# Conformer, gMLP and conv-FFN block on eight cores: convolution regrouped from four phases to eight, and parts of the order of work moved

### What does this kernel compute?

```python
y  = rms_norm(h, g1);  z = y @ w_in + b_in          # 1024 -> value | gate | u | v, 512 each
A  = silu(layer_norm(dwconv31(value * sigmoid(gate))))            # 512 channels
Bm = gelu(u) * (W_tril @ layer_norm(gelu(v)) + b_s)               # per 128-token block, 8 heads
h  = h + concat[A, Bm] @ w_out
up = dwconv3(rms_norm(h, g2) @ w_up);  gate, val = split(up)      # 1024 -> 2 x 2816
h  = h + (silu(gate) * val) @ w_down                              # 2816 -> 1024
out = rms_norm(h, g3)
```

### Which lines change?

- Convolution: 8 phases of 16 channels with 5 shifts instead of 4 phases of 32 channels with 9 shifts. Per 128 channels there are 40 matrices for 64 columns each instead of 36 for 128 columns. The matrices of a tile fill 5 ring units of 4,096 elements a partition (before: 4 of 4,608). `ain` and `bk` are 8 DMAs each instead of 4, with half as long runs; they are issued in two halves, at pairs 5 and 6 and at pairs 14 and 15. For tile 1 ScalarE and SyncE issue half of them each.
- `ylc`: two channel groups each at pairs 20 and 21, instead of one each at 18 to 21 (tiles 3 on).
- Tile 1 and halo: the spatial product S and its scale and bias (`mba`) come ahead of the U products; `ME` of tile 1 comes between them; outputs go to other buffers.
- Squares: the accumulator pair is the next in the FFN's rotation, and the first three squares of a stage wait for that pair alone, not for all 22 products of the FFN.
- End: a one-element Ln (`tab`) ahead of the last squares, and the last tile is stored in 8 chunks instead of 4.

```diff
-NPH = 4
-NSH = 9
+NPH = 8
+NCH = 128 // NPH
+NSH = 5
...
-    p += [("U", m, c) for m in both for c in range(4)] + [("gel", 0, (), range(4)), ("gel", 1, (), range(4))]
     p += [("rs", c) for c in range(4)]
-    p += [("S", m, c) for m in both for c in range(4)] + [("mb", m, c) for m in both for c in range(4)]
-    p += [("ylc", 1, range(4)), ("ME", 1), ("lna", 1), ("ylc", 0, range(4)), ("ME", 0), ("ra", 1)]
-    p += [("lnb", 1, range(4)), ("sil", 1)]
+    p += [("S", m, c) for m in (1, 0) for c in range(4)] + [("mba", 1, c) for c in range(4)]
+    p += [("U", 0, c) for c in range(4)] + [("gel", 0, (), range(4))] + [("mb", 0, c) for c in range(4)]
+    p += [("U", 1, c) for c in range(3)] + [("ylc", 1, range(4)), ("ME", 1), ("U", 1, 3), ("lna", 1)]
+    p += [("gel", 1, (), range(4)), ("ylc", 0, range(4)), ("ME", 0), ("ra", 1)]
+    p += [("lnb", 1, range(4)), ("sil", 1)] + [("mb", 1, c) for c in range(4)]
...
-                    5: [("ain", m), ("B", m, 2), ("vb", m, 2), ("B", m, 3), ("vb", m, 3)],
-                    6: [("U", m, 0), ("U", m, 1), ("gel", m, (0, 1), (0, 1))],
+                    5: [("ain", m, (0, 1, 2, 3)), ("B", m, 2), ("vb", m, 2), ("B", m, 3), ("vb", m, 3)],
+                    6: [("ain", m, (4, 5, 6, 7)), ("U", m, 0), ("U", m, 1), ("gel", m, (0, 1), (0, 1))],
...
-                    14: [("bk", m)],
-                    18: [("ylc", m, (0,))] if f > 1 else [],
-                    19: [("ylc", m, (1,))] if f > 1 else [],
-                    20: [("ylc", m, (2,))] if f > 1 else [],
-                    21: [("ylc", m, (3,))] if f > 1 else [("ylc", m, range(4))],
+                    14: [("bk", m, (0, 1, 2, 3))],
+                    15: [("bk", m, (4, 5, 6, 7))],
+                    20: [("ylc", m, (0, 1))] if f > 1 else [],
+                    21: [("ylc", m, (2, 3))] if f > 1 else [("ylc", m, range(4))],
...
-    p += [("sq3", nt, (6, 7)), ("st3", nt), ("r3", nt)] + [("fin", nt, k) for k in range(KD)]
+    p += [("tab", nt), ("sq3", nt, (6, 7)), ("st3", nt), ("r3", nt)] + [("fin", nt, k) for k in range(KD)]
...
-                n = pair_no[s, m, k // 2]
+                n, place = pair_place(s, m, k)
                 if k % 2 == 0:
-                    e.wait_ge(p_g, NFC * {"sq1": m - 2, "sq2": m - 1, "sq3": m}[s])
-                    if n >= NSET:
+                    if n - first_pair[ffn_of(s, m)] < NSET:
+                        e.wait_ge(p_g, place - NSET + 1)
+                    else:
                         e.wait_ge(p_sq, n - NSET + 1)
-                i = e.activation(out=acc[n % NSET][:, k % 2, :], in_=in_, func=AF.Square)
+                i = e.activation(out=acc[place % NSET][:, k % 2, :], in_=in_, func=AF.Square)
...
                 elif s == "fin":
                     k = it[2]
-                    if k % 2:
+                    if m == nt:
+                        e.wait_ge(d_fin, 8 * (m - 1) + k + 1)
+                        e.dma_start(out=out_d[m - 1][:, k, :], in_=x_of(m)[:, k, :]).then_inc(ost[k // 2], 16)
+                    elif k % 2:
```

More of the change, by code:

```diff
@@ L26 @@
 NX = 3
-SLOT_EL = 4608
+SLOT_EL = 4096
 CONV_K = 31
-NPH = 4
-NSH = 9
+NPH = 8
+NCH = 128 // NPH
+NSH = 5
+HC = NSH - 1
 MB = TT // NPH
@@ L45 @@
 NV = C_EPSL + 1
-K_WS, K_CA, K_SM, K_TR, K_BS = 0, 1024, 1600, 1728, 1856
-NCONST = 2368
-U_OUT, U_UP, U_DN, U_CV, NUNIT = 4, 6, 17, 25, 29
+K_WS, K_CA, K_SM, K_TR, K_BS = 0, 1024, 2304, 2432, 2560
+NCONST = 3072
+U_OUT, U_UP, U_DN, U_CV, NUNIT = 4, 6, 17, 25, 30
 def unit_el(u):
-    return 4096 if u < U_DN else 11 * 256 if u < U_CV else 4 * NSH * 128
+    return 4096 if u < U_DN else 11 * 256 if u < U_CV else 32 * 128
 def source(u, m):
@@ L61, in source, with units_of @@
         return "build" if m <= 2 else "load"
-    return "cast" if m == 1 or (m == 2 and u >= U_DN) else "load"
+    return "cast" if m <= kept_at(u) else "load"
 def kept_at(u):
     return 2 if u >= U_DN else 1
-def unit_of(item):
+def units_of(item):
     s = item[0]
     if s in ("G", "V"):
-        return item[2] // 2
+        return (item[2] // 2,)
     if s == "B":
-        return 2
+        return (2,)
     if s == "U":
-        return 3
+        return (3,)
     if s == "O":
-        return U_OUT + item[2] // 4
+        return (U_OUT + item[2] // 4,)
     if s == "up":
-        return U_UP + item[2] // 2
+        return (U_UP + item[2] // 2,)
     if s == "dn":
-        return U_DN + 2 * item[2] + item[3]
+        return (U_DN + 2 * item[2] + item[3],)
     if s == "C":
-        return U_CV + item[2]
-    return None
+        return (U_CV + item[2], U_CV + item[2] + 1)
+    return ()
 def make_plan(nt):
@@ L194, in uses_freed @@
     for i, it in enumerate(plan):
-        if (unit_of(it), max(it[1], 1)) in uses:
-            last[uses.index((unit_of(it), max(it[1], 1)))] = i
+        for u in units_of(it):
+            if (u, max(it[1], 1)) in uses:
+                last[uses.index((u, max(it[1], 1)))] = i
         if it[0] == "bh":
@@ L211, in unit_uses @@
     for it in plan:
-        u = unit_of(it)
-        if u is not None and (u < U_CV or it[1] > 1) and (u, max(it[1], 1)) not in uses:
-            uses.append((u, max(it[1], 1)))
+        for u in units_of(it):
+            if (u < U_CV or it[1] > 1) and (u, max(it[1], 1)) not in uses:
+                uses.append((u, max(it[1], 1)))
     return uses
@@ L266, in n_o, with n_s @@
     return 8 * n_ln(m) + k + 1
+def n_s(m, c):
+    return 4 * n_ln(m) + c + 1
 def n_pair(f, j):
@@ L292, in build_nc, with pair_place @@
     pair_no = pair_numbers(plan)
+    ffn_of = lambda s, m: {"sq1": m - 2, "sq2": m - 1, "sq3": m}[s]
+    first_pair = {}
+    for (s, m, _), n in pair_no.items():
+        first_pair.setdefault(ffn_of(s, m), n)
+    def pair_place(s, m, k):
+        n = pair_no[s, m, k // 2]
+        return n, NFC * ffn_of(s, m) + n - first_pair[ffn_of(s, m)]
     cast_val, keep_val, load_val = {}, {}, {}
@@ L310, in build_nc @@
         y1 = sb("y1", [128, KD, TT], BF16)
-        a = sb("a", [128, NPH, 4, 8 + MB], BF16)
-        aph = sb("aph", [128, 4, 4, 8 + MB], BF16)
+        a = sb("a", [128, NPH, 4, HC + MB], BF16)
+        aph = sb("aph", [128, NPH, 4, HC + MB], BF16)
         th = [sb(f"th{i}", [128, TT], F32) for i in range(2)]
@@ L325, in build_nc @@
         wsm = sb("wsm", [128, 8, 128], BF16)
-        cawb_t = sb("cawb", [128, 704], BF16)
+        cawb_t = sb("cawb", [128, 1408], BF16)
         bsb = sb("bsb", [128, 4, 128], F32)
@@ L341, in build_nc @@
         st_r = ps[:, 7, :]
-        vtc = vt[:].rearrange("x q (c m) -> x q c m", c=4)
-        cuc = cu[:].rearrange("x p (c m) -> x p c m", c=4)
+        vtc = vt[:].rearrange("x b t -> x (b t)").rearrange("x (q c m) -> x q c m", q=NPH, c=4)
+        cuc = cu[:].rearrange("x b t -> x (b t)").rearrange("x (p c m) -> x p c m", p=NPH, c=4)
         y1h = g[:, 0:2, :].rearrange("p a (b t) -> p (a b) t", t=128)
@@ L349, in build_nc @@
         gu1 = xbuf[0][:, 2:6, :]
+        s1 = [xbuf[0][:, 6, :], xbuf[0][:, 7, :], th[0][:], th[1][:]]
+        yc1 = g[:, 3:11, :]
         flat = lambda t: t.rearrange("p a b -> p (a b)")
-        cwt = [flat(g[:, 3:12, :]), flat(g[:, 12:21, :]), flat(sym[:, 0:9, :]), flat(sym[:, 9:18, :])]
+        cwt = [flat(g[:, 3:11, :]), flat(g[:, 11:19, :]), flat(sq), flat(y), flat(mx)]
         consts = flat(acc_all[:])[:, 0:NCONST]
@@ L354, in build_nc @@
         cawb = cawb_t[:]
-        caw = cawb[:, 0:576].rearrange("p (g d q) -> p g d q", g=16, d=NSH)
-        same = cawb[:, 576:704].rearrange("p (c q) -> p c q", q=NPH)
+        caw = cawb[:, 0:1280].rearrange("p (g d q) -> p g d q", g=4 * NPH, d=NSH)
+        same = cawb[:, 1280:1408].rearrange("p (c q) -> p c q", q=NPH)
         maskT = consts[:, K_TR:K_BS]
@@ L359, in build_nc @@
         vth = bbuf[0][:].unsqueeze(1)
-        guh, cvh_t, cuh_t = (bbuf[1][:, 16 * i:16 * i + 16].rearrange("p (a b) -> p a b", b=4) for i in range(3))
-        cvh, cuh = (t.rearrange("x q c -> x c q") for t in (cvh_t, cuh_t))
+        guh = bbuf[1][:, 0:16].rearrange("p (a b) -> p a b", b=4)
+        cvh_t, cuh_t = (bbuf[1][:, 128 + 32 * i:160 + 32 * i].rearrange("p (a b) -> p a b", b=4) for i in range(2))
+        cvh = cvh_t.rearrange("x q c -> x c q")
+        cuh = cuh_t[:, NPH - 4:NPH, :].rearrange("x q c -> x c q")
         ych, mxh, sqh = (bbuf[1][:, 48 + 16 * i:64 + 16 * i].bitcast(BF16).rearrange("p (k t) -> p k t", t=4)
@@ L438, in unit_done @@
                 return (pe_dh, 4 * (m - 1) + s + 1) if h == 0 else (pe_dn, 8 * (m - 1) + 2 * s + 2)
-            return pe_c, n_cv(m, u - U_CV)
+            return pe_c, n_cv(m, (32 * (u - U_CV) + 31) // (NPH * NSH))
         def pe(e):
@@ L443, in pe, with weights @@
             held = {}
-            def weights(it):
-                key = (unit_of(it), max(it[1], 1))
+            def weights(it, u=None):
+                key = (units_of(it)[0] if u is None else u, max(it[1], 1))
                 n = use_no[key]
@@ L455, in weights @@
                     else:
```

(115 more changed lines are left out.)

30 lines of the change are left out of this document (16 added, 14 removed).

### Where does the old version spend its time?

How to read it: one execution, slowest core, us unless ns; L and a number is a source line. 1 busy time by engine, 2 the same in 40 slices (tenths; PEclk the granted TensorE clock), 3 DMA queues, 4 the chain that set the end, 5 groups by cost and what they waited for, 6 DMA issues and landing times.

```text
span 1512.5 us, 25335 instructions; the slowest of 8 cores (1505.3 to 1512.5 us)
## 1 busy us (share of the span) xinstructions
PE 1411.9 (93%) x8036; PEld 677.6 (45%) x8036; DVE 892.0 (59%) x1738; ACT 891.3 (59%) x1327; POOL 574.4 (38%) x484
## 2 busy tenths in 40 slices
PE   4868977799999999999999999999999999999996
PEld 2523444344554445444454445444454445544442
DVE  3655585454684557655585556754585556844742
ACT  3175644646667467756658376755658466755751
POOL 0001344522464334622355234632346223622751
PEclk9978998999999999999999999999999999999998
DMA  9899889876699967945687547945677556845642
GB/s 192 158 215 274 175 185 242 189 137 177 190 247 244 251 186 246 258 136 177 206 236 217 163 144 242 265 133 194 188 239 227 154 168 197 256 133 168 200 130 75
DMA packets 151138, 295.54 MB, mean 195 GB/s; under 512 B 6496, under 2 KB 47584, under 8 KB 148832
## 3 DMA queue, kind: packets, MB, share of 16 engines
q1 hardware_dynamic: 123792, 251.70, 54.1%
q0 software_dynamic: 17424, 29.36, 13.7%
q10 hardware_dynamic: 9792, 12.86, 3.7%
HBM read 265.31 MB, written 45.09 MB: 205 GB/s over the span
## 4 chain that ended last, share of the span: by engine, by line
PE 71%; DMA 9%; ACT 6%; DVE 5%; issue 5%; POOL 3%; ACTq 1%; DVEq 0%; SPq 0%; POOLq 0%
PE ps L577 28%; PE ps L601 16%; PE ps L505 11%; PE ps L563 7%; DMA cu<-vt 4%; PE ps L513 3%; PE ps L544 3%; DMA ring<-wup 2%; PE ps L484 2%; DMA kept<-ring 2%; POOL sym L1069 1%; DVE vb L884 1%; POOL g L1023 1%; DVE acc L992 1%; ACT acc L765 1%
## 5 line engine op out<-in xcount | busy, mean ns | idle before, releaser
L577 PE MATMUL ps<-sym,ring 128*128 128x512 bf16 x2816 | 637.1, 383 | 23.1 <-DVE uh L997 11.0
L577 PEld LDWEIGHTS ps<-sym,ring 128*128 128x128 bf16 x2816 | 274.0, 98 | 354.6 <-issue 38.8
L1087 POOL TENSOR_TENSOR acc<-acc,bb 128x511 f32<-128x511 f32 x176 | 223.4, 1269 | 513.4 <-DVE acc L994 513.3
L601 PE MATMUL ps<-g,ring 128*128 128x512 bf16 x1408 | 311.7, 382 | 0.7 <-DVE uh L997 0.7
L760 ACT ACTIVATE acc<-ps,vecs_s 128x512 f32<-128x512 f32 x176 | 136.7, 777 | 268.3 <-PE ps L577 254.8
L989 DVE SCALAR_TENSOR_TENSOR acc<-ps,vecs_s,acc 128x510 f32<-128x510 f32 x176 | 131.4, 747 | 216.7 <-ACT bb L762 212.9
L1023 POOL TENSOR_TENSOR g<-acc 128x512 bf16<-128x512 f32 x176 | 226.7, 1290 | 0.0
L601 PEld LDWEIGHTS ps<-g,ring 128*128 128x128 bf16 x1408 | 138.5, 98 | 169.6 <-issue 6.1
L1069 POOL TENSOR_TENSOR sym<-acc 128x512 bf16<-128x512 f32 x76 | 95.4, 1270 | 230.0 <-ACT acc L624 230.0
L505 PE MATMUL ps<-y,ring 128*128 128x512 bf16 x768 | 176.5, 384 | 0.0
L624 ACT ACTIVATE acc<-xb 128x512 f32<-128x512 f32 x152 | 88.0, 623 | 135.2 <-DVE xb L960 78.0
(11 more groups left out here) (111 smaller groups left out, 1175.7 us busy)
## 6 DMA issues: line engine op xcount, KB each, us to landing
ring<-kept SPq DMA_DIRECT2D x119, 1024.0 KB, 6.3
ring<-kept SPq DMA_DIRECT2D x48, 704.0 KB, 4.4
ring<-kept SPq DMA_DIRECT2D x24, 1152.0 KB, 8.3
kept<-ring SPq DMA_DIRECT2D x17, 1024.0 KB, 14.7
xb<-xt SPq DMA_DIRECT2D x16, 1024.0 KB, 8.7
out<-xb SPq DMA_DIRECT2D x32, 512.0 KB, 3.2
ring<-wup POOLq DMA_DIRECT2D x11, 1024.0 KB, 16.9
ring<-wdn POOLq DMA_DIRECT2D x16, 704.0 KB, 13.2
```

The costliest lines, as they stand in the source:

```text
L577: i = e.matmul(o, sv[:, k, col:col + 128], y[:, k, :], start=k == 0, stop=k == KD - 1)
L601: ins = e.matmul(o, rv[:, c, i * 128:(i + 1) * 128], g[:, 11 * h + c, :], start=h == 0 and c == 0, stop=h == 1 and c == 10)
L1087: e.tensor_tensor(out=ag[:, 1:TT], in0=ag[:, 1:TT], in1=bbuf[q % 2][:, 0:TT - 1], op=ALU.add).then_inc(p_add, 1)
```

### What were the times without the change?

| | |
|---|---|
| time, median of 3 | 1510.2 us (1509.27 to 1511.44) |
| the profiled execution's own time | 1514.05 us |
| its span, slowest core (core 3) | 1512.5 us |
| spans of the cores | 1505.3 to 1512.5 us |
| busy: PE / DVE / ACT / POOL | 93% / 59% / 59% / 38% |
| DMA | 295.54 MB, mean 195 GB/s |
| chain that ended last, by engine | PE 71%, DMA 9%, ACT 6%, DVE 5%, issue 5%, POOL 3% |
| chain, largest lines | L577 (up) 28%, L601 (down) 16%, L505 (G, V) 11%, L563 (O) 7%, DMA cu<-vt (`bk`) 4% |

### Did it help?

Slower: a run takes 2.1% more time than it did.

The changed kernel takes 1542.5 us (median of 4, 1540.2 to 1548.8) against 1510.8 us (median of 4); the ratio is 1.0209, 95% interval 1.0175 to 1.0243. It became slower by 32 us where 20 us less were forecast. The profiled execution took 1540.24 us, its slowest core 1538.6 us.

The account below looks back on a forecast made before the run. The prediction took TensorE to bound the kernel from about 300 us, and the loading of the float32 weights before that. Its terms, 17 + 4 + 2 - 3 = 20 us saved, gave 1490 us, range 1481 to 1502.

Parts of the forecast that it names:

- the matrices' saving: FFN stages 2 to 7: 64-column matrices at 34 to 40 ns save 2.3 to 3.3 us a tile, about 17 us.
- The seam of a tile: Tile end: Identity and Square pushed back 1.3 us, earlier squares returning about as much; charged 0.5 us, 3 in all.
- The start: Start of the kernel: the new order shortens the latency by perhaps 8 us, of which 4 us are kept.
- The end: End of the kernel: the 1.28 us table load leaves the path, the last store is half as large; 2 us together.
- The strongest way to slower: DMA back takes twice 11.60 us, lands behind pair 20; TensorE waits some 5 us a tile; 1525 us, slower chance 0.06.

### Why was the prediction wrong?

**The main cause.** The regrouped convolution makes TensorE faster exactly where VectorE has no time to give, and its fifth weight unit delays the load of the weights that follow. In pairs 8 to 13 of the FFN stages 2 to 7, where the convolution stands, VectorE was already busy for 25.07 of 27.83 us in the kernel before. With the change, TensorE's matrices took 20.0 us less in these six tiles, and TensorE waited 32.7 us more. The numbers that show it: with the convolution alone put back to four phases the ratio to the kernel before was 1.0039 instead of 1.0209; with the convolution kept in eight phases, but four of VectorE's final products a tile and their two stores moved from pairs 11 and 13 to 14 and 15, it was 1.0033. That small move returns 27 of the 32 us. It does not make the matrices' saving visible: with it TensorE is still idle for 32.8 us in the six tiles instead of 15.5, 9.0 us more of it for VectorE's normalised v and 8.7 more for the sums of squares.

Putting the convolution back also halves the number of its transfers (four instead of eight each way). Their price was not run alone; none of the waits that grew in the changed kernel names them.

**How the loss comes about.** Before, the convolution of a tile took four units of the five-slot ring; now it takes five, and each chunk reads from two of them. By the plan's order the unit of pair 14 therefore takes a slot that is read until the third of the four convolution chunks, at pair 11, instead of the second, at pair 9. In SyncE's queue that load then stands behind the store of two final products, and the store waits for VectorE, which is more than a pair behind TensorE there. In one tile VectorE finished these products at 1140.8 us, the load was issued at 1141.3 and landed 7.3 us later, while TensorE had been free since 1145.5 and started at 1148.8; the DMA engines moved nothing for the last 5 us before the load. The waits add up to 15.9 us in five tiles. With the two final products put behind the third chunk in VectorE's and SyncE's order, that wait fell to 0.2 us and 14 us came back. The Trainium skill, in PSUM — Partial Sum Buffer, section Engine vs sequencer instructions, says that the queues of ScalarE, VectorE and GpSimd are strict FIFO. The trace agrees for VectorE, which ran these two final products (1139.37 us) ahead of the eviction of the third chunk (1140.68), though that chunk's matrices had ended by 1136.8. For SyncE's queue it is this trace that shows it: a load that needs 7.28 us stood behind a store on which it does not depend.

**Step that failed: that TensorE bounds the kernel from 300 us on, so that the matrices' saving lies on the path.** I put 64 columns at 34 to 40 ns a matrix and 2.3 to 3.3 us a tile, about 17 us in the six tiles of the FFN stages 2 to 7; they measured 38.8 us for 1,120, 34.6 ns each, and 3.3 us a tile. The size was right, its place was not. A busy share of 99% over the six tiles (1020.1 of 1035.6 us) hid that in these pairs TensorE and VectorE were both full: the spatial product already waited for VectorE in every tile (3.5 us in six). With the saving that wait became 12.0 us, 1.4 us more a tile; the two chunks ahead of it had become 1.7 us shorter, so most of what they saved was waited for again. When the spatial product was put behind the third chunk, the wait for v vanished and 19.7 us of waits for VectorE's reads of the up products stood there, against 8.3 with the final products alone moved behind that chunk: the wait moved with the order of TensorE's work, it did not go. The Trainium skill, in TensorE: Matmul & The Clock Gate, section Wait — 56ns, not 53.3ns?, gives N / 2.4 GHz + about 2.5 ns from one matmul's start to the next at that clock. By it an estimate for 64 columns is 29.2 ns; the trace agrees with 1.20 us for 40 of them, 30 ns each.

**Step that was missing: the fifth ring unit.** I charged the larger number of units (five instead of four in a ring of five slots) nothing and gave no reason. It made the largest single wait, 15.9 us in the six tiles, and took 14 us of the kernel's time by the run that removed it.

**The seam of a tile, charged 0.5 us.** At a tile's end TensorE waits between two groups of down products for the sums of squares. I expected two pairs of Identity and Square behind the last pair to cost 1.3 us and the earlier squares to return as much. The wait for the sums of squares grew from 9.5 to 14.8 us in six tiles, 1.1 us for each of the five tiles that have it, so nothing was returned. Behind it comes a cost that no term of mine had: in one tile the 44 down products took 11.19 us at clock 0.85 instead of 9.50 us at 1.00, and so in three of the five. With the convolution in four phases the same 14.8 us of wait were there, and that kernel was 6 us slower than the one before; that the seam makes these 6 us was read from the trace and not run by itself. Identity and Square spread over pairs 19 to 21 gained nothing (ratio 1.0190): TensorE waited 2.8 us less for the sums, but at pair 19 ScalarE stood 14.5 us for the DMA that brings the convolution back, and the down products waited 8.6 us.

**The clock.** The up products (first line of each pair) and the down products of these tiles are the same before and after:

```profile
346.13:1381.72 1035.59, 471.13 (x2113) 204.43 (x2112) 1.00 0.69 203
346.13:1381.72 1035.59, 232.98 (x1057) 103.71 (x1056) 1.00 0.69 203
```

```profile
346.85:1409.47 1062.62, 480.92 (x2113) 206.26 (x2112) 0.98 0.67 200
346.85:1409.47 1062.62, 236.89 (x1057) 104.62 (x1056) 0.98 0.67 200
```

Yet they were busy for 704.1 us before and 717.8 us after. So the account of the six tiles is: 32.7 us more idle, 13.7 us more busy time of the same products at a lower clock, 20.0 us less convolution, 26.4 us in all, against 27.0 measured. I had counted waits at their own length; some also slowed what came behind them.

**The start, of which I kept 4 us.** This term failed too: stage 2 begins at 346.9 us against 346.1. I had expected the new order to shorten the latency by perhaps 8 us and the loading of the float32 weights to take half of it back. The latency itself hardly shrank: the first up product starts 0.6 us earlier (125.9 against 126.5), and in the first 131 us TensorE is idle for 47.3 us instead of 43.2; one new wait is 7.2 us for VectorE ahead of the O products. The DMA share from 64 to 110 us is 1.01 against 1.00. What held the start was not tried and stays open.

**The end, 2 us.** Stage 8 and the end took 129.1 instead of 130.8 us; the table load of 1.28 us is gone from the chain. This step was right in size; the share of the smaller last store was not measured alone.

**The strongest way to slower.** I named the DMA that brings the convolution back landing behind pair 20, with a time of 1525 us. Its pieces landed in 11.1 us instead of 9.9, and in the six tiles neither ScalarE nor TensorE waited for it. The direction was thought of, the mechanism was another. It was close by, though: with one Identity at pair 19, ScalarE stood for this DMA in five tiles.

### What carries over to other kernels?

Before work is taken off the busiest engine, look at the stretch where it is taken and ask which other engine is full there: a window of one tile showed VectorE at 25.07 of 27.83 us, beside TensorE at 26.96. Count what a new shape does to the buffers behind it (five units in a ring of five slots), and follow each load's queue to see which wait stands ahead of it. When a wait moves instead of shrinking under a new order, take work out of the stretch: moving four of VectorE's products a tile, with their stores, was worth 27 us.

### What did the runs show of the hardware?

TensorE's clock fell after some short waits inside otherwise full stretches. In the kernel after, the wait for the sums was 2.96 us in five tiles; in three of them the 44 down products behind it took 11.18 us, in two 9.50 us. In the kernel before, with waits of 1.67 us in three tiles, they took 9.50 us each time; of its two waits of 2.2 to 2.3 us, one was followed by 10.6 us. The mean of 0.85 over one such group hides two levels, 0.50 (1.2 GHz) and 1.00 (2.4 GHz), as two rows of it show (the third number from the right):

```profile
1192.50:1193.50 1.00, 1.00 (x4) 0.38 (x3) 0.79 (x2) 0.91 (x3) 0.00 (x0) 0.50 0.00 0
1195.50:1196.50 1.00, 1.00 (x6) 0.46 (x5) 0.54 (x1) 1.00 (x2) 0.00 (x0) 1.00 0.00 0
```

In the run with the final products behind the third chunk, a wait of 3.21 us at the spatial product was followed by 16 up products in 5.21 us, against 3.62 us for the next 16.

Issuing a DMA took ScalarE's time: four issues on its queue took 3.29 us in one tile of that run, and its next activation began 3.50 us after the last had ended.
